# A new order of strips, transfers and filters in the first three blocks of a prologue, and column sums at places of their own

**Profile.** How to read it: one execution, slowest core, us unless ns; L and a number is a source line. 1 busy time by engine, 2 the same in 40 slices (tenths; PEclk the granted TensorE clock), 3 DMA queues, 4 the chain that set the end, 5 groups by cost and what they waited for, 6 DMA issues and landing times.

```text
span 1622.6 us, 22528 instructions
## 1 busy us (share of the span) xinstructions
PE 1584.8 (98%) x8524; PEld 1301.6 (80%) x8524; DVE 1103.3 (68%) x1324; ACT 753.0 (46%) x902; POOL 81.4 (5%) x156
## 2 busy tenths in 40 slices
PE   6999999999999999999998999999999999999998
PEld 3556677888888888888877888888888888888886
DVE  3777776688789868778767666666665556555556
ACT  5442325633544434444445545555445554444444
POOL 0010110000000000100000000000000000000000
PEclk9999999999999999999998999999999999999999
DMA  9999968666677768966884777777776666656553
GB/s 329 329 325 376 324 200 257 203 197 198 181 228 234 227 216 265 297 214 217 298 289 169 228 229 240 237 231 236 238 230 201 190 186 207 195 194 193 193 193 119
DMA packets 264769, 377.74 MB, mean 233 GB/s; under 512 B 14161, under 2 KB 223420, under 8 KB 263164
## 3 DMA queue, kind: packets, MB, share of 16 engines
q1 hardware_dynamic: 243008, 297.57, 58.2%
q0 software_dynamic: 20800, 78.91, 14.3%
q10 hardware_dynamic: 892, 0.33, 0.1%
HBM read 372.57 MB, written 4.19 MB: 232 GB/s over the span
## 4 chain that ended last, share of the span: by engine, by line
PE 86%; DMA 6%; DVE 4%; issue 2%; ACT 1%; ACTq 0%; SPq 0%; DVEq 0%
PE ps L1679 39%; PE ps L1686 19%; PE ps L1694 7%; PE ps L1696 6%; PE ps L1695 6%; DMA a2raw<-in_w_ada 3%; PE ps L1619 1%; DMA ada_raw<-in_w_ada 1%; DMA a2k<-in_w_ada 1%; DVE acck L1055 1%; DVE lo L1123 1%; DVE acc L1055 1%; PE ps L1818 1%; PE ps L1830 0%; PE ps L1609 0%
## 5 line engine op out<-in xcount | busy, mean ns | idle before, releaser
L1452 DVE TENSOR_TENSOR lo<-raw,hi 128x1024 fp32r<-128x1024 f32 x252 | 308.4, 1225 | 245.6 <-ACT hi L883 245.2
L1679 PE MATMUL ps<-hx,hi 128*128 128x512 f32 x1392 | 437.6, 396 | 1.5 <-DVE lo L1452 0.8
L883 ACT ACTIVATE hi<-raw 128x1024 fp32r<-128x1024 f32 x252 | 267.5, 1063 | 312.9 <-PE ps L1686 200.0
L629 ACT ACTIVATE hi<-raw 128x1024 fp32r<-128x1024 f32 x224 | 237.3, 1063 | 277.1 <-PE ps L1686 163.1
L1679 PE MATMUL ps<-hxc,hi 128*128 128x512 f32 x1088 | 346.0, 399 | 0.0
L1686 PEld LDWEIGHTS ps<-hx,lo 128*128 128x128 f32 x1408 | 265.4, 188 | 62.8
L1123 DVE TENSOR_TENSOR lo<-raw,hi 128x1024 fp32r<-128x1024 f32 x224 | 269.3, 1221 | 67.5 <-ACT hi L629 67.2
L1686 PE MATMUL ps<-hx,lo 128*128 128x256 f32 x1408 | 277.3, 278 | 0.0
L1686 PEld LDWEIGHTS ps<-hxc,lo 128*128 128x128 f32 x1088 | 204.4, 188 | 48.3
L1686 PE MATMUL ps<-hxc,lo 128*128 128x256 f32 x1088 | 213.9, 278 | 0.0
L1679 PEld LDWEIGHTS ps<-hx,hi 128*128 128x128 f32 x1392 | 211.9, 189 | 2.4 <-DVE lo L1452 1.0
(11 more groups left out here) (329 smaller groups left out, 1690.0 us busy)
## 6 DMA issues: line engine op xcount, KB each, us to landing
raw<-in_w_in SPq DMA_DIRECT2D x160, 512.0 KB, 4.6
a2raw<-in_w_ada POOLq DMA_DIRECT2D x96, 512.0 KB, 5.1
raw<-in_ffn_gate SPq DMA_DIRECT2D x88, 512.0 KB, 4.5
raw<-in_ffn_up SPq DMA_DIRECT2D x88, 512.0 KB, 4.5
raw<-in_ffn_down SPq DMA_DIRECT2D x88, 512.0 KB, 3.7
ada_raw<-in_w_ada SPq DMA_DIRECT2D x64, 512.0 KB, 10.3
a2k<-in_w_ada POOLq DMA_DIRECT2D x32, 512.0 KB, 6.6
raw<-in_w_out SPq DMA_DIRECT2D x32, 512.0 KB, 5.6
```

Of the source, the lines that this page charges most:

```text
L629: nc.scalar.activation(high_of(uu), raw[:, slot_of(uu), :], ACT.Copy).then_inc(hi_done, 1)
L883: nc.scalar.activation(hi[:, slot, :], raw[:, uu % RING, :], ACT.Copy).then_inc(hi_done, 1)
L1452: V.tensor_tensor(lo[:, uu % RING, :], raw[:, uu % RING, :], hi[:, uu % 4, :].bitcast(f32), SUB).then_inc(lo_done, 1)
L1679: mm(bank(b + t), (hi[:, uu % 4, :] if w_h is None else w_h)[:, c0:c0 + P], feat[:, k, :], start=first, stop=False)
```

**Timings so far.**

| | before |
|---|---|
| median of 3 runs | 1626.24 us (1623.18 to 1627.95) |
| the profiled execution, time / span | 1624.39 / 1622.6 us |
| granted TensorE clock, mean | 0.995 |
| PE busy | 1584.8 us (98%) |
| DVE busy | 1103.3 us (68%) |
| ACT busy | 753.0 us (46%) |
| HBM read | 372.57 MB, 232 GB/s over the span |

**Task.**

```python
sh1, sc1, g1, sh2, sc2, g2 = modulation(c[:, None, :], w_ada[layer], b_ada[layer])
csh1, csc1, cg1, csh2, csc2, cg2 = modulation(c_ctx, w_ada[layer], b_ada[layer])
hc = rmsnorm(ctx, norm_pre_mix[layer]) * (1.0 + csc1) + csh1
s_f, s_b = context_states(hc, w_in[layer], ...)
hx = rmsnorm(x, norm_pre_mix[layer]) * (1.0 + sc1) + sh1
x = x + g1 * rmsnorm(mixer(hx, s_f, s_b, GRID_W, mix_p), norm_post_mix[layer])
hx = rmsnorm(x, norm_pre_ffn[layer]) * (1.0 + sc2) + sh2
x = x + g2 * rmsnorm(swiglu(hx, ffn_gate[layer], ffn_up[layer], ffn_down[layer]),
                     norm_post_ffn[layer])
```

**Change tried.**

- A fourth strip buffer (`ada_raw3`), so that the first four strips are issued without a wait; then three weight units and the context tokens, then strips 4 to 7, and the first three blocks' further transfers in a new order.
- The strips of blocks 0 to 2 stand after other pieces; two filter pairs move from block 1 to block 2; the eight spectra follow pieces 5 to 11 of block 2 and piece 0 of block 3; `filt_f` and `filt_b` hold one half each.
- The accumulations beside the k and v blocks go from 32 to 28 and begin in block 2 instead of block 1. The other 4 of the second shift (tiles 12 to 15 of its second half) go to `acck2` in the mixer, and are summed over the partitions before the feed-forward.
- The first sums of the second shift leave `columns` of block 5 for a place behind piece 9 of that block; the second ones go from block 7 to behind the first unit after the blocks. VectorE takes them in `shift`, with semaphores of their own.
- Near the feed-forward VectorE forms the second scale after two small steps of the norm instead of before them, and the load of `x1` is split in two.

```diff
         ada_raw = [at(f"ada_raw{i}", O_M + o * KB, [P, 4, 512]) for i, o in enumerate((0, 8, 48))]
+        ada_raw.append(at("ada_raw3", O_RAW + 12 * KB, [P, 4, 512]))
...
+        acck2 = at("acck2", O_M + 52 * KB, [P, 1024])
...
-        A2_CHUNK = [3, 2, 4, 5]
-        A2_KV = [(), (7, 9, 11), (1, 3, 5, 7, 9, 11), (1, 3, 5, 7, 9, 11), (1, 9, 11),
-                 (1, 3, 5, 7, 9, 11), (1, 3, 5, 7, 9, 11), (1, 3)]
+        NKS = 28
+        SUM_AT = (5, 9)
+        A2_KV = [(), (), (7, 9, 11), (1, 3, 6, 9, 11), (1, 3, 6, 9, 11), (0, 2, 4, 11),
+                 (1, 3, 5, 8, 10), (0, 2, 4, 6, 8, 9)]
         A2_AT = ([28 + int(2.4 * a) for a in range(19)] + [81, 86, 91, 96, 99, 102, 105, 108, 110, 112, 119, 121, 123]
-                 + [138 + int(1.7 * a) for a in range(13)] + [160 + 6 * a for a in range(5)]
-                 + [198 + int(1.6 * a) for a in range(14)])
+                 + [137 + int(1.5 * a) for a in range(16)] + [162, 170, 178, 186]
+                 + [192 + int(1.6 * a) for a in range(16)])
+
+        def a2_part(a):
+
+            if a < NKS:
+                return 3, a // 16, a % 16, a2k[:, a % 2, :], acck[:]
+            if 60 <= a < 64:
+                return 3, 1, a - 48, a2raw[:, a % 2, :], acck2[:]
+            chunk, r = (2, a - NKS) if a < 60 else (4, a - 64) if a < 96 else (5, a - 96)
+            half = r % 2
+            return chunk, half, r // 2, a2raw[:, a % 2, :], acc[:, 1024 * half:1024 * (half + 1)]
 
         def a2_at(u):
-            return [32 + a for a, v in enumerate(A2_AT) if v == u]
+            return [NKS + a for a, v in enumerate(A2_AT) if v == u]
...
-        AFTER = [{3: "a", 5: "xa", 7: "at", 8: "a", 9: "c"},
-                 {2: "a", 4: "a", 6: "a", 8: "a", 9: "tc"},
-                 {0: "a", 1: "at", 3: "a", 5: "a", 7: "c", 10: "a"}]
+        AFTER = [{5: "axa", 7: "at", 8: "a", 9: "c"},
+                 {1: "a", 3: "a", 5: "a", 7: "a", 8: "t", 9: "c"},
+                 {0: "a", 1: "a", 3: "a", 5: "a", 6: "t", 7: "c", 10: "a"}]
         AFTER += [{0: "a", 1: "t", 3: "a", 5: "a", 7: "c", 10: "a"} for _ in range(NB - 5)]
-        AFTER += [{0: "a", 1: "t", 3: "a", 5: "a", 7: "c"}, {6: "s"}]
+        AFTER += [{0: "a", 1: "t", 3: "a", 5: "a", 7: "c"}, {}]
         MOD_AT = [0, 9] + [7] * (NB - 2)
-        FILT_AFTER = [{}, {0: 0, 2: 1, 4: 2, 6: 3}] + [{}] * (NB - 2)
-        SPEC_AFTER = {0: 0, 1: 1, 2: 2, 3: 3, 4: 4, 6: 5, 8: 6, 11: 7}
+        FILT_AFTER = [{}, {4: 0, 6: 1}, {1: 2, 3: 3}] + [{}] * (NB - 3)
+        SPEC_AFTER = {(2, 5): 0, (2, 6): 1, (2, 7): 2, (2, 8): 3, (2, 9): 4, (2, 10): 5, (2, 11): 6,
+                      (3, 0): 7}
         LR_AFTER = {3: 0, 4: 1, 5: 2}
         LR_LAST = 2
-        LOW_AT = [(), (6, 9, 11)] + [(1, 5, 10)] * (NB - 2)
+        LOW_AT = [(), (7, 9, 11)] + [(1, 5, 10)] * (NB - 2)
+
+        def ada_slot(n):
+
+            return n if n < 4 else (n - 4) % 3
+
+        def ada_arrival(n):
+
+            return ada_in[ada_slot(n)], 32 if n < 4 else 32 * ((n - 4) // 3 + 2)
...
             def ada_load(n):
-                if n >= 3:
+                if 4 <= n < 7:
+                    sp.wait_ge(ada_mm, n - 3)
+                elif n >= 7:
                     sp.wait_ge(ada_mm, n - 2)
                 for c_ in range(2):
-                    sp.dma_start(ada_raw[n % 3][:, :, 256 * c_:256 * (c_ + 1)],
+                    sp.dma_start(ada_raw[ada_slot(n)][:, :, 256 * c_:256 * (c_ + 1)],
                                  ada[:, 4 * (n % 4):4 * (n % 4) + 4, c_,
-                                     256 * (n // 4):256 * (n // 4 + 1)]).then_inc(ada_in[n % 3], 16)
+                                     256 * (n // 4):256 * (n // 4 + 1)]).then_inc(ada_arrival(n)[0], 16)
...
-                    sp.wait_ge(a2_done, 32)
-                    sp.wait_ge(ada_cols, NB + 1)
+                    sp.wait_ge(a2_done, NKS)
+                    sp.wait_ge(s_sum, 2)
...
+            def filter_load():
+                for half in range(2):
+                    sp.dma_start(outw[HID * half:HID * (half + 1), :],
+                                 out_w[:, HY * half:HY * (half + 1)]).then_inc(s_win, 16)
+                sp.dma_start(win[:], k_win.rearrange("(t p) n -> p t n", p=P)).then_inc(s_win, 16)
+
+            for n in range(4):
                 ada_load(n)
-            ada_load(3)
             weight_load(0)
             weight_load(1)
             sp.dma_start(toks[:, 2, :], ctxt[0:P, :]).then_inc(s_ctx[0], 16)
             weight_load(2)
             sp.dma_start(toks[:, 3, :], ctxt[P:2 * P, :]).then_inc(s_ctx[1], 16)
-            for b in range(NB - 1):
+            for n in range(4, 8):
+                ada_load(n)
+            weight_load(3)
+            ada_load(8)
+            ada_load(9)
+            weight_load(4)
+            filter_load()
+            ada_load(10)
+            weight_load(5)
+            ada_load(11)
+            weight_load(6)
+            weight_load(7)
+            sp.dma_start(lrw[:], w_in.rearrange("(k p) n -> p k n", p=P)
+                         [:, :, C_LR:C_LR + 2 * RANK]).then_inc(s_lrw, 16)
+            weight_load(8)
+            for b in range(2, NB - 1):
                 for n in range(3):
                     ada_load(4 * b + 4 + n)
                 weight_load(3 * b + 3)
                 ada_load(4 * b + 7)
                 weight_load(3 * b + 4)
-                if b == 0:
-                    for half in range(2):
-                        sp.dma_start(outw[HID * half:HID * (half + 1), :],
-                                     out_w[:, HY * half:HY * (half + 1)]).then_inc(s_win, 16)
-                    sp.dma_start(win[:], k_win.rearrange("(t p) n -> p t n", p=P)
-                                 ).then_inc(s_win, 16)
                 weight_load(3 * b + 5)
...
-            pool.wait_ge(kv_pe, 12)
+            pool.wait_ge(kv_pe, 20)
             pool.dma_start(cp[:, K_FWD:K_SEL], k_pack[:, K_FWD:K_SEL]).then_inc(s_fwd, 16)
             kk_half = kk[:].rearrange("p a b n -> p a (b n)")
-            for a in range(7):
+            pool.wait_ge(kv_pe, 26)
+            for a in range(4):
...
             start_step("sine", 0)
-            start_step("sine", 1)
             rows(0)
             cut_high(0)
             first_modulate(0, 0)
             first_modulate(1, 0)
+            start_step("sine", 1)
...
             for b in range(1, NB):
                 cut_high(3 * b + 3)
-                if b == 2:
-                    for m in range(5):
-                        spectrum(m)
+                if b == 3:
+                    spectrum(7)
                 cut_high(3 * b + 4)
                 if b == NB - 1:
                     cut_high(3 * b + 5)
                 if b < NB - 1:
                     rows(b + 1)
                     if b == 2:
-                        spectrum(5)
+                        for m in range(3):
+                            spectrum(m)
                     modulate(b + 1, 0)
+                    if b == 2:
+                        spectrum(3)
                     modulate(b + 1, 1)
                     if b == 2:
-                        spectrum(6)
+                        for m in range(4, 7):
+                            spectrum(m)
                     cut_high(3 * b + 5)
-                if b == 2:
-                    spectrum(7)
...
+            normalize(0, slice(256, D))
             unit_low(2)
+            start_step("sine", 2)
             inverse(1)
             normalize(1, slice(0, 256))
-            normalize(0, slice(256, D))
             first_features(0, 1)
             first_features(1, 1)
             normalize(1, slice(256, D))
-            start_step("sine", 2)
+            columns(1)
             unit_low(3)
-            columns(1)
             features(1, 0)
             features(1, 1)
-            unit_low(4)
             for b in range(1, NB):
                 for idx in range(12):
                     kv_evac(b, idx)
-                    if b == 1 and idx == 0:
-                        unit_low(5)
+                    if b < NB - 1 and idx == MOD_AT[b]:
+                        columns(b + 1)
+                    if b == 1 and idx in (1, 5):
+                        unit_low(4 + idx // 5)
                     if idx in FILT_AFTER[b]:
                         filter_pair(FILT_AFTER[b][idx])
                     if idx in LOW_AT[b]:
                         unit_low(3 * b + 3 + LOW_AT[b].index(idx))
                     if idx in A2_KV[b]:
                         a2(sum(len(x_) for x_ in A2_KV[:b]) + A2_KV[b].index(idx))
-                    if b == NB - 1 and idx == 8:
-                        dve.wait_ge(ada_cols, NB + 1)
-                        shift(8)
+                    if (b, idx) == (SUM_AT[0], SUM_AT[1] + 1):
+                        dve.wait_ge(s_sum, 1)
+                        shift(0).then_inc(s_shift, 1)
                     if b < NB - 1:
-                        if idx == MOD_AT[b]:
-                            columns(b + 1)
```

(155 more changed lines are left out.)

13 lines of the change are left out of this document (1 added, 12 removed).

**Effect.** New time over old: 0.9985, so close to no change.

| | before | after |
|---|---|---|
| median, this comparison | 1624.16 us (1620.78 to 1629.1, 20 runs) | 1622.27 us (1619.4 to 1625.58, 20 runs) |
| ratio to the kernel before | | 0.9985, 95% interval 0.9979 to 0.9992 |
| profiled execution, span | 1622.6 us | 1622.3 us |

The account below looks back on a forecast made before the run. TensorE bounds the k and v blocks from about 100 us; before that, VectorE and transfers. Gains of 5 and 3 us less 1.5 us make 6.5 us, 1626.2 to about 1619.5 us, range 1610 to 1627 us.

Parts of the forecast that it names:

- a change within 0.3%: Whole kernel: the outcome of a time within 0.3% of the kernel before, given a chance of 0.32.
- TensorE is full from 100 us on, and only the first 100 us can give: Blocks of k and v: TensorE busy 20.00 of 20 us at 120 to 140 us, so gains come only before about 100 us.
- 5 us since the first strips are asked for earlier: Start: a fourth buffer brings first columns and first piece earlier; gain 5 us, a third of a strip's 15.09 us.
- 3 us from VectorE's lighter block 1: Block 1: three accumulations and two filter pairs leave; half of 5.6 us of filter and feature waits, 3 us, is gained.
- 1.5 us lost in the spectra: Spectra one piece apart, each needing ScalarE's copy of the one before: about two spectra of 0.86 us charged, 1.5 us.
- later blocks "keep their products and their length": Blocks of k and v after the first 100 us or so: products and length unchanged, no gain or loss counted.
- the new column sums before the feed-forward fall into idle time: Before the feed-forward: column sums of the four accumulations moved into the mixer add a little, in a stretch with idle time.

Follow-up runs that it names:

- The first edit alone: Kernel after the change, with only VectorE's first shift taken directly behind the features that follow piece 9 of block 5: 1616.59 us, ratio 0.9952 to the kernel before.
- the second edit on top of it: Kernel after the change, with the first shift taken earlier and the second shift sums one unit later: 1616.89 us, ratio 0.9960 to the kernel before.

**Why the prediction was right in its direction and too high in its size.**

The main cause of the small gain: the new order in the first three blocks of k and v gave 8 us, and about 6 of them were lost again at the two new places of the shift sums (the column sums that give the feed-forward's shift). There TensorE waited 2.08 us for a shift of 0.16 us that stood behind the forming of a weight unit's low part on VectorE, and 1.86 us for the last accumulation, and ran at half clock for some microseconds behind each wait (granted 0.57 and 0.52 over 4 us). In the profiled execution nearly all of the rest went at the start of the feed-forward. With nothing changed but that VectorE takes the first shift one piece earlier, the kernel took 1616.59 us, a ratio of 0.9952 instead of 0.9985; with the second sums one unit later as well the profiled span was 1612.4 us instead of 1622.3 us, and the median 1616.89 us.

The range, 1610 to 1627 us, would have held a change without any effect too (the median of three runs before was 1626.24 us), so it says little that 1622.27 us fell into it. The gain was 2.4 us by the ratio where 6.5 were forecast, and what came, a change within 0.3%, had been given the smaller chance (0.32 against 0.6). That the time is no further from the 1619.5 us of the forecast is in part luck: the kernel before, run beside it, was itself 2.1 us faster this time, 1624.16 us.

- Forecast: TensorE is full from 100 us on, and only the first 100 us can give. Right up to about 188 us: at the columns of block 5 (135 us in the kernel before) the kernel after is 7.95 us ahead, at those of block 7 (184 us) 8.0 us with the moved sums counted, so the blocks between gave nothing. Behind that TensorE was not full in the kernel before: it was busy for 3.27 of 4 us at 212 to 216 us and again at 216 to 220 us, with a wait of 0.73 us in each, and both waits are gone in the kernel after.
- Forecast: 5 us since the first strips are asked for earlier, a third of a transfer of 15.09 us. The size was near, 3.95 us at the first piece, by luck, for the reason was another. The transfer that was priced belongs to the fifth strip, which stands behind the first pieces and for which TensorE waited only 0.34 us; none of the first four strips' products of the kernel before waited for a transfer, and in the kernel after the fourth waited 0.76 us. What came earlier was the first strip's product, at 13.09 instead of 16.16 us: in the kernel before it stood behind two waits for small weights of the sine network (1.86 and 2.40 us), in the kernel after it and six dummies fill that time. With this product put back behind the sine network's, and the fourth strip's request behind it, the waits came back (1.40 and 2.12 us) and the first piece came 2.42 us later. The ratio was 0.9996, with an interval (0.9982 to 1.0011) that overlaps that of the change, so how much of the 3.95 us reaches the end stays open; an execution that was 2.6 us late at the first piece was still 2.5 us late at the columns of block 7.
- Forecast: 3 us from VectorE's lighter block 1. Near, a little low, though the 5.6 us of waits that it halved were partly others: 0.73 us of them stood at 214 us and 0.85 us ahead of the first piece. TensorE's waits from the first piece's end to 100 us fell from 5.4 us (the filters' 2.43 and 1.0, the features' 1.28 and two small ones) to 0.5 us, and the lead grew by 4.0 us.
- Forecast: 1.5 us lost in the spectra (the transforms of the filters), which now stand one piece apart. Didn't come: no product of the spectra waits in the new trace. They last 0.86 us each as before. (The sum itself, 1626.2 less 6.5, is 1619.7 us and not 1619.5.)
- Forecast: later blocks "keep their products and their length". This is the step that failed. The sum had no term for the sums' new places, though the change puts a new order there: sums on TensorE, a shift on VectorE, and a strip that may not start before it. In the kernel before the first sums ran inside the columns, where VectorE came to the bank anyway. The missing term measured 3.55 us at the first place (about 2.1 of wait and 1.4 of clock) when VectorE took the shift one piece earlier. At the second it measured 4.8 us: with only the second sums one unit later, the way from the columns of block 8 to the mixer's first products on `vc` took 67.04 us instead of 71.88 us. The first edit alone had also shortened the second wait to 0.85 us, so that the second edit on top of it brought `vc` only another 1.9 us (268.86 to 267.00 us).
- Forecast: the new column sums before the feed-forward fall into idle time. Not quite. They lasted 3.55 us at a falling clock (0.63 at 866 to 870 us, 0.95 in the kernel before), VectorE waited 1.57 us for them, and a lead of 2.2 us at the first of the column sums there was 1.0 us at the transposes behind them and 0.3 us at those near 884 us, as at the end. With the first shift one piece earlier and the second sums one unit later nothing was lost by the end: the lead over the kernel before was 10.1 us at `vc` and 10.2 us at the end, and the new sums lasted 2.62 us. So this loss doesn't come in every execution; how often it does isn't shown.

The Trainium skill's page "TensorE: Matmul & The Clock Gate" (Part 1, What's actually happening) says that the throttled state is the default and activity releases it, at one of two rates. The traces agree on the two rates at the start: in the kernel before the first strip's products took 1.93 us and the second's, the same work, 1.06 us.

**What to carry to other kernels.**

When a small operation gets a place of its own, write down for each engine what stands directly ahead of it in that engine's list, and who may not go on without it: a shift of 0.16 us, done late on VectorE, stopped TensorE for 2.08 us. Where the wait is for the last of many accumulations, look at their transfers too: VectorE waited 1.98 and 0.46 us for the last two tiles. Price a wait of a full TensorE with what follows it, as half clock behind it took 1.4 us here on top of 2.1. And check a gain by the same product in both traces at several points, since the ends alone (0.3 us apart) hid 8 us won and nearly all of them lost. A wait's length in the old trace doesn't price an earlier start: the 15.09 us transfer cost 0.34 us of waiting, and the 4.3 us of waits ahead of the first strip weren't in the forecast.

**What the runs showed of the hardware.**

- In a full stretch the granted clock fell behind short waits of TensorE that stood beside column sums. A wait of 2.08 us behind 1.84 us of such sums and one piece was followed by 0.57 at 184 to 188 us, and with eight products in the wait it stayed 1.00. A wait of 1.86 us ahead of the sums was followed by 0.52 at 232 to 236 us, and one of 0.85 us ahead of them, with the first shift earlier, still by 0.64 at 228 to 232 us; with the sums one unit later and no wait, the clock was 1.00 at 232 to 240 us. It isn't the wait's length alone: in the kernel before a wait of 2.43 us, with no such sums by it and ending at 65.33 us, was followed by windows at 1.00.
- Executions of one kernel differ in this. With the first shift earlier and the second sums later they went from 1614.2 to 1625.38 us, with mean clocks of 0.995 and 0.990. A gain of a few microseconds in a trace can be as large as this spread.
- At the start products ran at half rate though the clock column says 1.00: five dummies (products that nobody reads) took 2.50 us from 20.21 us in one profile and 1.38 us from 17.56 us in another of the same start, and the first piece came at 29.94 and 27.35 us.
